# Seven products of quarter size per pair of row blocks in the output projection

### What is the reference?

```python
merged = jax.nn.sigmoid(proj[..., COL_GA:COL_GB]) * branch_a + jax.nn.sigmoid(proj[..., COL_GB:]) * branch_b
out = merged @ w_o
x_new = layer_norm(DEEPNORM_ALPHA * x + gate * out, ln_g, ln_b)
...
def layer_norm(x, g, b):
    xf = x.astype(jnp.float32)
    mu = xf.mean(-1, keepdims=True)
    var = jnp.mean(jnp.square(xf - mu), -1, keepdims=True)
    return ((xf - mu) * lax.rsqrt(var + LN_EPS) * g.astype(jnp.float32) + b.astype(jnp.float32)).astype(x.dtype)
```

### What does the change do?

Two blocks of 128 rows form a pair. Its 256 x 1024 by 1024 x 1024 product is cut into quarters (128 rows, 512 channels, 512 columns) and made with seven products of quarters instead of eight. Four of the seven left operands are sums of quarters, which GpSimd makes; four of the seven right operands are sums of quarters of `w_o`, which VectorE makes during the last supertile. Each of the seven operands on either side has its own high and low part. Three products are copied out of their bank by ScalarE before the next is added there, and VectorE joins banks and copies into the four quarters of the result (`join`). GpSimd gates the first block of each pair, VectorE the second. The rest of the layer norm is as before, with its steps for two blocks put between the splits of the next pair. The sample block is multiplied without that scheme, with the weight forms that exist: two and three products of quarters for its two halves.

```diff
+HALF_D = D // 2
+PARTS = ("11", "12", "s2", "s1", "s3", "s4", "22")
+GROUP = (("11", "12", "s4"), ("s3", "s1", "s2", "22"))
+S_AT = {"s3": 0, "s1": 1, "s2": 2, "s4": 3}
...
+        m_raw = sb("m_raw", [P, KT, 2 * P])
+        with ExitStack() as early:
+            gate_s = sb_in(early)("gate_s", [SAMP, D])
+        s_raw = sb("s_raw", [P, len(S_AT), KH, P])
+        near = sb("forms_near", [P, 3, 2, KH, P], F32R)
+        chunk_a = sb("w_o_chunk_a", [P, HALF_D], F32R)
+        far = sb("forms_far", [P, len(PARTS) - 3, 2, KH, P], F32R)
+        y, kept = sb("y_res", [P, 2, D]), sb("kept", [P, 3, HALF_D])
+        chunk_b = sb("w_o_chunk_b", [P, HALF_D], F32R)
+        x, gate_p, junk = first["x"], first["gate_p"], first["junk"]
+        ln_g, ln_b, centred = w_raw[0], w_raw[1], gates[:, :, :, :].rearrange("p r a n -> p (r a n)")[:, 0:D]
...
+        ps_p = [ctx.enter_context(nc.psum_tensor(f"ps_out{j}", [P, 512], F32)) for j in range(4)]
...
+        one, other = slice(0, P), slice(P, 2 * P)
+        quarter = {"11": m_raw[:, top_k, one], "12": m_raw[:, low_k, one], "21": m_raw[:, top_k, other], "22": m_raw[:, low_k, other]}
+        of_sum = lambda m: s_raw[:, S_AT[m]]
+        source = lambda i: of_sum(PARTS[i]) if PARTS[i] in S_AT else quarter[PARTS[i]]
+        form = lambda i: (near[:, i, 0], near[:, i, 1]) if i < 3 else (far[:, i - 3, 0], far[:, i - 3, 1])
...
+        corner = lambda k, m: raw_rows(k)[0 if m in ("11", "s2", "s1") else 1][:, left if m in ("11", "12", "s2", "22") else right]
+        set_of = lambda p: ps_p if p % 2 == 0 else ps_m
+        BANK = {"11": 0, "s2": 0, "s3": 0, "22": 0, "12": 1, "s1": 2, "s4": 3}
...
+            def product(p, i):
+                m = PARTS[i]
+                out = set_of(p)[BANK[m]]
+                pe.wait_ge(f_lo, NFORM * p + i + 1)
+                if p == 0:
+                    pe.wait_ge(wf_lo, NFORM * (KH - 1) + nth_of[m] + 1)
+                if p == 1 and i == 0:
+                    pe.wait_ge(prod_done, NF * NSUP)
+                if p >= 2:
+                    if m == "11":
+                        od.wait(pe, "c21", p - 2)
+                    elif BANK[m]:
+                        oc.wait(pe, {"12": "c11", "s1": "c22", "s4": "c12"}[m], p - 2)
+                if m in ("s2", "s3", "22"):
+                    cp.wait(pe, {"s2": "p1", "s3": "u2", "22": "u3"}[m], p)
+                hi, lo = form(i)
+                for k in range(KH):
+                    (ah, al), (bh, bl) = (hi[:, k, :], lo[:, k, :]), w_form[m, k]
+                    begin = k == 0 and m not in ("s2", "s3", "22")
+                    pe.matmul(out[:, :], ah, bl, start=begin, stop=False, skip_group_check=True)
+                    pe.matmul(out[:, :], al, bh, start=False, stop=False, skip_group_check=True)
+                    last = pe.matmul(out[:, :], ah, bh, start=False, stop=k == KH - 1, skip_group_check=True)
+                last.then_inc(p_done, 1)
...
+            def samples():
+                rows_ = slice(0, SAMP)
+                pe.wait_ge(f_lo, NFORM * NPR + 2)
+                oc.wait(pe, "c11", NPR - 2)
+                od.wait(pe, "c21", NPR - 2)
+                times(ps_p[0][rows_, :], rows_, ((0, "11"), (1, "12")), 0, True, True).then_inc(last_done, 1)
+                times(ps_p[1][rows_, :], rows_, ((0, "11"), (0, "s1"), (1, "s4")), 0, True, True).then_inc(last_done, 1)
...
+        AT_F = {0: ((0, 0), (0, 1)), 2: ((1, 0),), 3: ((1, 1),), 4: ((2, 0),), 5: ((2, 1),), 6: ((3, 0),), 7: ((3, 1),)}
...
+            def low_weights(k, g):
+                rows_free(dve, k, g)
+                (r1, r2), done = raw_rows(k), len(GROUP[1]) * k
+
+                def put(dst, a, b, op, n):
+                    tt(dst, a, b, op).then_inc(wf_sum, 1)
+                    dve.wait_ge(wf_sum, done + n)
+                if g == 1:
+                    dve.wait_ge(wf_lo, NFORM * k + len(GROUP[0]))
+                    put(r2[:, right], r2[:, right], r1[:, right], ALU.subtract, 1)
+                    put(r1[:, right], r1[:, right], r1[:, left], ALU.subtract, 2)
+                    put(r1[:, left], r2[:, right], r1[:, left], ALU.add, 3)
+                    put(r2[:, left], r2[:, left], r1[:, left], ALU.subtract, 4)
+                for m in GROUP[g]:
+                    hi, lo = w_form[m, k]
+                    dve.wait_ge(wf_hi, NFORM * k + nth_of[m] + 1)
+                    tt(lo, corner(k, m), f32(hi), ALU.subtract).then_inc(wf_lo, 1)
...
+            def low(p, i):
+                cols = slice(0, P if p < NPR else SAMP)
+                hi, lo = form(i)
+                dve.wait_ge(f_hi, NFORM * p + i + 1)
+                tt(lo[:, :, cols], source(i)[:, :, cols], f32(hi[:, :, cols]), ALU.subtract).then_inc(f_lo, 1)
...
+            def join(p, name):
+                Y, X, Z, V = set_of(p)
+                p1, u2, u3 = (kept[:, n, :] for n in range(3))
+                if name == "c11":
+                    if p:
+                        dve.wait_ge(y_out[0], 16 * p)
+                    dve.wait_ge(p_done, NFORM * p + 2)
+                    cp.wait(dve, "p1", p)
+                    ins = tt(y[:, 0, left], X[:, :], p1, ALU.add)
+                elif name == "t":
+                    dve.wait_ge(p_done, NFORM * p + 4)
+                    cp.wait(dve, "u2", p)
+                    ins = tt(y[:, 0, right], Z[:, :], u2, ALU.add)
+                elif name == "c22":
+                    if p:
+                        dve.wait_ge(y_out[1], 16 * p)
+                    cp.wait(dve, "u3", p)
+                    ins = tt(y[:, 1, right], Z[:, :], u3, ALU.add)
+                else:
+                    dve.wait_ge(p_done, NFORM * p + 6)
+                    oc.wait(dve, "t", p)
+                    ins = tt(y[:, 0, right], y[:, 0, right], V[:, :], ALU.add)
+                oc.done(ins, name)
+
+            def gate_pair(p):
+                dve.wait_ge(p_done, NFORM * p + 7)
                 dve.wait_ge(gate_const, 16)
-                if m < P:
-                    dve.wait_ge(late_const, 16 * (2 + NSEQ))
-                if b >= 2:
-                    dve.wait_ge(y_out[j], 16 * (b // 2))
-                do(tt(yj, ps_o[j][0:m].rearrange("p a n -> p (a n)"), (gate_p if m == P else gate_s)[0:m, :], ALU.mult), "gated")
-                dve.wait_ge(x_in[j], 16 * (b // 2 + 1))
-                do(sts(out=yj, in0=x[0:m, j, :], scalar=ALPHA, in1=yj, op0=ALU.mult, op1=ALU.add), "sum")
-                oa_steps.wait(dve, "total", b)
-                do(dve.tensor_scalar(mean[0:m], o_total[0:m, 0:1], -1.0 / D, None, ALU.mult), "mean")
-                if b == 0:
-                    dve.wait_ge(late_const, 16 * (2 + NSEQ))
-                else:
-                    od_steps.wait(dve, "y", b - 1)
-                do(sts(out=centred[0:m], in0=yj, scalar=mean[0:m], in1=ln_g[0:m, :], op0=ALU.add, op1=ALU.mult), "centred")
-                oa_steps.wait(dve, "squares", b)
-                do(dve.tensor_scalar(var[0:m], ssq[0:m], 1.0 / D, LN_EPS, ALU.mult, ALU.add), "var")
-                oa_steps.wait(dve, "root", b)
-                do(dve.reciprocal(rstd[0:m], o_root[0:m]), "rstd")
-                od_steps.done(sts(out=yj, in0=centred[0:m], scalar=rstd[0:m], in1=ln_b[0:m, :], op0=ALU.mult, op1=ALU.add), "y")
+                oc.wait(dve, "c12", p)
+                do(tt(y[:, 1, left], set_of(p)[0][:, :], gate_p[:, left], ALU.mult), "c21", p)
+                do(tt(y[:, 1, right], y[:, 1, right], gate_p[:, right], ALU.mult), "g1", p)
+                for j in range(2):
+                    dve.wait_ge(x_in[j], 16 * (p + 1))
+                    if j == 0:
+                        dve.wait_ge(row_gated, p + 1)
+                    do(sts(out=y[:, j, :], in0=x[:, j, :], scalar=ALPHA, in1=y[:, j, :], op0=ALU.mult, op1=ALU.add), f"sum{j}", p)
...
+            def centre(p):
+                dve.wait_ge(late_const, 32)
+                for j in range(2):
+                    oa.wait(dve, f"total{j}", p)
+                    do(dve.tensor_scalar(mean[:, j:j + 1], o_total[:, j:j + 1], -1.0 / D, None, ALU.mult), f"mean{j}", p)
+
+            def finish_pair(p):
+                for j in range(2):
+                    oa.wait(dve, f"squares{j}", p)
+                    do(sts(out=y[:, j, :], in0=y[:, j, :], scalar=mean[:, j:j + 1], in1=ln_g, op0=ALU.add, op1=ALU.mult), f"centred{j}", p)
+                    do(dve.tensor_scalar(var[:, j:j + 1], ssq[:, j:j + 1], 1.0 / D, LN_EPS, ALU.mult, ALU.add), f"var{j}", p)
+                    oa.wait(dve, f"root{j}", p)
+                    do(dve.reciprocal(rstd[:, j:j + 1], o_root[:, j:j + 1]), f"rstd{j}", p)
+                    do(sts(out=y[:, j, :], in0=y[:, j, :], scalar=rstd[:, j:j + 1], in1=ln_b, op0=ALU.mult, op1=ALU.add), f"y{j}", p)
+
+            def period(p):
+                if p:
+                    gate_pair(p - 1)
+                    low(p, 6)
+                low(p + 1, 0)
+                if p:
+                    centre(p - 1)
```

(193 more changed lines are left out.)

178 lines of the change are left out of this document (98 added, 80 removed).

### Where does the old version spend its time?

The page is one execution under the profiler, slowest core; times in us unless marked ns, Lnnn a source line. Parts: engine busy times, 40 slices in busy tenths (PEclk is TensorE's granted clock), DMA queues, the critical chain, the costliest instruction groups (busy, mean ns, idle before and its releaser), DMA issues. The chain is left out here.

```text
span 2454.4 us, 45084 instructions
## 1 busy us (share of the span) xinstructions
PE 2343.6 (95%) x16926; PEld 2069.5 (84%) x16926; DVE 1587.7 (65%) x4065; ACT 1130.4 (46%) x2381; POOL 268.3 (11%) x461
## 2 busy tenths in 40 slices
PE   5999999999999999999999999969998899999998
PEld 2777788888999999999999967648888699999886
DVE  6867676554453766767555377758996877665665
ACT  4444444444422444444444376737776533331323
POOL 0000000000121110110000000233321011111000
PEclk8999999999999999999999999989999699999999
DMA  7232323333432322233322290975565655556442
GB/s 263 95 112 95 112 101 106 105 118 108 170 101 82 101 99 92 102 117 98 112 94 98 77 370 36 338 243 153 162 189 195 203 156 181 172 159 219 141 142 99
DMA packets 231864, 350.78 MB, mean 143 GB/s; under 512 B 47830, under 2 KB 167230, under 8 KB 226400
## 3 DMA queue, kind: packets, MB, share of 16 engines
q1 hardware_dynamic: 175232, 217.09, 28.4%
q0 software_dynamic: 34400, 119.40, 12.7%
q10 hardware_dynamic: 22016, 11.40, 1.6%
HBM read 240.45 MB, written 107.39 MB: 142 GB/s over the span
## 5 line engine op out<-in xcount | busy, mean ns | idle before, releaser
L304 PE MATMUL ps_f<-m_lo,w_hi 128*128 128x272 f32 (+1 forms) x2436 | 790.0, 324 | 12.7 <-DVE m_lo L614 6.1
L304 PE MATMUL ps_f<-m_hi,w_hi 128*128 128x272 f32 (+1 forms) x2436 | 794.0, 326 | 0.0
L304 PE MATMUL ps_f<-m_hi,w_lo 128*128 128x272 f32 (+1 forms) x2436 | 785.2, 322 | 0.0
L304 PEld LDWEIGHTS ps_f<-m_lo,w_hi 128*128 128x128 f32 x2436 | 459.1, 188 | 67.6 <-issue 32.3
L304 PEld LDWEIGHTS ps_f<-m_hi,w_lo 128*128 128x128 f32 x2436 | 459.9, 189 | 37.0
L304 PEld LDWEIGHTS ps_f<-m_hi,w_hi 128*128 128x128 f32 x2436 | 459.0, 188 | 33.8
L678 DVE TENSOR_TENSOR stage<-partial,ps_f 128x512 f32<-128x512 f32 (+2 forms) x348 | 171.3, 506 | 318.8 <-PE ps_f L304 307.3
L429 ACT ACTIVATE partial<-ps_f 128x272 f32<-128x272 f32 (+1 forms) x348 | 160.8, 462 | 392.6 <-PE ps_f L304 390.9
L391 ACT ACTIVATE w_hi<-w_raw 128x512 fp32r<-128x512 f32 x348 | 213.1, 625 | 204.1 <-PE ps_f L304 128.1
L585 DVE TENSOR_TENSOR w_lo<-w_raw,w_hi 128x512 fp32r<-128x512 f32 x348 | 238.9, 687 | 85.1 <-ACT w_hi L391 81.5
L703 DVE SCALAR_TENSOR_TENSOR conv<-stage,side,conv 128x1024 f32<-128x1024 f32 x108 | 138.4, 1281 | 8.1 <-ACT conv L445 6.8
(11 more groups left out here) (531 smaller groups left out, 4433.2 us busy)
## 6 DMA issues: line engine op xcount, KB each, us to landing
w_raw<-in_w_feat SPq DMA_DIRECT2D x58, 1024.0 KB, 5.9
gates<-scratch_g_d SPq DMA_DIRECT2D x56, 256.0 KB, 3.1
z_f<-scratch_z_d ACTq DMA_DIRECT2D x13, 768.0 KB, 4.7
scratch_conv_d<-conv POOLq DMA_DIRECT2D x18, 544.0 KB, 3.0
scratch_conv_d<-conv POOLq DMA_DIRECT2D x18, 512.0 KB, 2.9
kc<-in_k_cache SPq DMA_DIRECT2D x8, 1152.0 KB, 15.0
vc<-in_v_cache POOLq DMA_DIRECT2D x8, 1152.0 KB, 16.9
w_ada<-in_w_ada SPq DMA_DIRECT2D x8, 1024.0 KB, 14.9
```

Of the source, the lines that this page charges most:

```text
L304: last = pe.matmul(out[:, 0:n], l[:, cols], r, start=start and k == 0 and nth == 0, stop=k == KH - 1 and nth == 2, skip_group_check=not start)
```

### How long did it take before?

| | before |
|---|---|
| three runs | 2463.8, 2454.89, 2463.05 us; median 2463.05 |
| the profiled execution | 2456.28 us, its span 2454.4 us |
| busy over the span | TensorE 95%, VectorE 65%, ScalarE 46%, GpSimd 11% |
| mean granted TensorE clock | 0.979 of full speed |
| last supertile of the merge | 2213.4 to 2260.0 us |
| output projection, TensorE | 2260.0 to 2445 us |
| granted clock from 2133 to 2445 us | 1.00 |
| last result on VectorE ends | 2450.6 us |

### What did the forecast say?

The prediction took VectorE to replace TensorE as the output projection's limit; its terms, -5 + 3 + 2 + 2 us and minus 1 to 3 for middle pairs, came to no change: 2462 us, range 2448 to 2478.

### Did it help?

The edit cost 1.5% of the run time.

The changed kernel took 2494.3 us (median of four runs, 2491.0 to 2499.2); the kernel before 2462.0 us beside it. The ratio is 1.0148, 95% interval 1.0128 to 1.0169: slower by some 36 us by the ratio (the two medians lie 32.3 us apart), outside the range of the prediction.

What follows compares the result with a forecast made beforehand.

Steps and rivals of the forecast that it cites:

- VectorE takes the pace over: Output projection: VectorE, not TensorE, would set the pace, at 21.4 to 21.8 us per pair, nearly what it was.
- the list of VectorE's durations: Per pair in the output projection: low parts, joins, half gates, sums, centrings, scalings and small instructions, 17.4 us of VectorE work.
- the 4 us of waits: Output projection: VectorE's chain with the other engines was to add about 4 us of waits per pair.
- GpSimd's gate adds 0.4 us: Each pair: GpSimd's 1024-column gate takes 2.4 us between last join and first sum, and adds 0.4 us.
- The strongest way to slower: Output projection: VectorE and GpSimd slow each other, a pair takes 23.5 us, about 2478 us in all; slower had 0.16.
- the sum: Whole kernel: -5 + 3 + 2 + 2 us, and minus 1 to 3 for middle pairs, taken as no change.
- The last supertile and the first copy, 2 + 3 us: Stalls in the merge's last supertile, VectorE nearly full, cost 2 us; TensorE stalls some 3 us at the first copy.
- The first and the last pair, 5 us of gain: Output projection: the first and last pair, with less VectorE work, keep most of their gain, about 5 us together.
- The tail, 1 to 2 us: End of the output projection: the last pair's finish pushes the sample rows' finish later by 1 to 2 us.
- 1 to 3 in the middle: Output projection: the pairs between first and last were to save 1 to 3 us in all.
- the 19 us of saved products: Output projection: if TensorE stayed the limit, the triples saved would sum to 28 x 0.680 = 19 us.

### Why was the prediction wrong?

The names used here: a pair of blocks is 256 rows, and its time is the distance between two pairs' first copies out of a bank. VectorE's half gate is its multiplication of 512 columns by the gate with both inputs in SBUF; its sums add the residual, and its centrings and scalings are the two passes of the layer norm, 1024 columns each. The "stage" runs from the last transposes before the last supertile to the end of the last VectorE instruction.

**Main cause.** The kernel became slower, by 1.48%, because GpSimd's new instructions read SBUF while VectorE runs instructions with two SBUF inputs, and each stands still while the other runs. VectorE's share of that in seven pairs is 24.7 us: 14 sums of 1638 ns instead of 1225, 13 centrings of 1676 and 12 scalings of 1570 instead of 1285, seven half gates of 2171 instead of 692 make 5.8 + 5.1 + 3.4 + 10.4 us. A pair took 25.3 us with GpSimd's arithmetic and 20.5 without, 33 us in seven; the other 8 us are waits that it brings along. Late row sums and late stores are among them; how the 8 us divide was not measured. The chain of waits of a pair runs through VectorE's queue, ScalarE's copy and the landing of a store, so this passes into the time. With GpSimd's row sums and gate left out of the pairs the kernel took 2460.3 us, 1.0013 times the kernel before, and all these instructions were back at their lengths. With two memsets of the same total length in place of GpSimd's gate, which write SBUF and read nothing, the half gates were back at 0.69 us and the stage was 13.8 us shorter. For the row sums there is no such run: that they block is read from the instructions' lengths beside them.

**"VectorE takes the pace over", a pair of 21.4 to 21.8 us.** Right in that TensorE loses the pace, wrong in size: a pair took 25.3 us. The failing step is the list of VectorE's durations. Every one of them came from a stretch in which GpSimd did nothing but issue transfers (1.1 us of work in 22), and was used beside some 9 us of GpSimd arithmetic per pair. The list came to 17.4 us of work; VectorE was busy for 16.8 us of a pair without GpSimd's arithmetic and for 20.8 with it. Without it a pair took 20.5 us, so the 4 us of waits that the prediction added were 1 us too many.

**GpSimd's gate adds 0.4 us.** It was taken as a wait for a result. The same kind of instruction on data that nobody reads, with nobody waiting, still cost most of it: the stage was 4.7 us shorter, against 13.8 us with two memsets in its place. The half gate beside the memsets took 0.69 us, beside the arithmetic 1.67 us. The row sums were not counted as a cost at all. Made and not used, they left the time at 1.0133 of before (1.0148 with their use; the two intervals overlap).

**The strongest way to slower.** The prediction named it: VectorE and GpSimd slow each other, a pair takes 23.5 us, 2478 us in all. It gave slower 0.16. Both the chance and the 23.5 us were too small, and for one reason: no row was asked for on what a VectorE instruction takes beside a GpSimd one. The prediction's own price for GpSimd's gate was 2.4 us; had all of it stood in VectorE's way instead of 0.4 us, the sum would have been 2 us a pair and 14 us in all longer, by an estimate from its own figures. The Trainium skill (SBUF — State Buffer, Who interferes with whom) has the rule for that: the shared ports are an exclusive lock between a VectorE instruction with two SBUF inputs and a GpSimd instruction that reads SBUF. The trace agrees: the half gate placed behind GpSimd's gate took 2.17 us for 0.69.

**The stores.** That the joins wait for the finished rows to land was not named in the sum. With constant rows stored, and so no wait, the time fell by 11 us; with GpSimd's arithmetic out of the pairs, 4.3 us of such waits were left between 2280 and 2430 us, one of 2.2 and one of 2.0 us, in just the two pairs that took 22 us where the other five took 20. In the trace a store is issued 0.3 to 0.6 us after its scaling and lands 4.2 to 5.6 us later.

**The last supertile and the first copy, 2 + 3 us.** Measured 5.1 and 3.2, and nearly the same in every run (60 to 62 us from the stage's start to the first copy). The copy was right to 0.2 us. The supertile took 52.6 us instead of 47.5. The chain of waits shows a 7.3 us landing of rows of `w_o`, after which VectorE's 28 low parts and 16 sums come in a heap and TensorE waits for banks. A part of it is the main cause once more. GpSimd makes the first pair's row sums there, and VectorE's low parts and sums of `w_o` beside them, 0.68 us and (four together) 2.86 us elsewhere, take

```profile
2246.81 2.26 DVE L3626 TENSOR_TENSOR w_tail_lo<-x_res,w_hi_ahead 128x512 fp32r<-128x512 f32 x1
2248.99 1.78 DVE L3626 TENSOR_TENSOR w_tail_lo<-x_res,w_tail_lo 128x512 fp32r<-128x512 f32 x1
...
2252.21 3.96 DVE L3615 TENSOR_TENSOR x_res<-x_res 128x512 f32<-128x512 f32 x4
```

```profile
2247.20 3.02 POOL L3916 TENSOR_TENSOR s_raw<-m_raw 128x512 f32<-128x512 f32 x2
2250.31 1.63 POOL L3916 TENSOR_TENSOR s_raw<-s_raw,m_raw 128x512 f32<-128x512 f32 x1
2252.01 1.43 POOL L3916 TENSOR_TENSOR s_raw<-m_raw,s_raw 128x512 f32<-128x512 f32 x1
```

That is 3.8 us of standing still in the changed kernel. Every run kept these row sums, so what they cost in time is not shown. The prediction had seen VectorE nearly full there and allowed too little.

**The first and the last pair, 5 us of gain.** Two pairs were to keep a saved product each, 2.7 us. In the changed kernel the first pair took 25.5 us, 3.7 more than before; without GpSimd's arithmetic in the pairs it took 19.7, 2.1 less. At the end there was nothing to gain: the sample rows' four more triples of matmuls, which the prediction mentions and leaves out of its sum, take what the last pair saves. From the last pair's third product on TensorE has 40 triples in either kernel.

**The tail, 1 to 2 us.** Measured 3.3. TensorE took 29.0 us for those 40 triples, without idle time but at a mean granted clock of 0.95, instead of 27.3 at 1.00 before. Then the last pair's finish ends only at 2487.4 us, when TensorE is just done, and the sample rows' first gate starts after it; that is the other 1.6 us.

**A near hit would have been luck.** Without GpSimd's arithmetic in the pairs the time, 2460.3 us, is within 2 us of the predicted 2462. But there seven pairs gained 8.6 us, where the prediction had some 4 to 6 (1 to 3 in the middle and 2.7 in the first); the supertile and the first copy cost 8.6 us, where it had 5; and the end cost 2.7 us, where it had a gain. The errors cancel.

**Where the 19 us of saved products went.** They are real. In a run without GpSimd's arithmetic in the pairs, without the waits for stores and with ScalarE's first copy ahead of its two totals, a pair took 19.0 to 19.4 us from the second copy on, for 21.8 before, and seven distances together 132.8 us for 152.4. But of these 19.6 us the supertile, the first copy and the tail take back most: that run was only 0.24% faster than the kernel before (ratio 0.9976), some 6 us. It still had the first pair's row sums in the supertile. In that run the copy's place and the stores changed together; what the copy's place is worth rests on the five pairs of 19.7 to 20.0 us, in which no store held VectorE up, in the run without GpSimd's arithmetic alone, against 19.0 to 19.4 with the copy first. Left open is how the 24.7 us divide exactly between gate and row sums, since taking out either shifts the other against VectorE's order.

### What carries over to other kernels?

Before work is moved to GpSimd beside a busy VectorE, list which VectorE instructions have two SBUF inputs and count GpSimd's reading time on top of them, in both directions; durations read where GpSimd was idle are lower bounds. In these runs GpSimd's memsets, which only write SBUF, and VectorE instructions with one PSUM input went free. And where a product saved on the fullest engine is bought with copies, sums and splits elsewhere, follow one round trip through all queues: here the copy that stood behind two totals was worth some 0.6 us per pair, and the weights' preparation, 5.1 us in the last supertile, ate a quarter of the gain.

### What did the runs show of the hardware?

- Exclusion is all but whole: a VectorE multiplication of 512 columns (0.69 us) that started at 2323.58 us ended 0.55 us after GpSimd's 2.78 us gate had, and a GpSimd sum of 1.28 us took 2.15 us beside a VectorE centring.
- GpSimd memsets of 1536 columns (1.39 us each) left the half gate at 0.69 us in all seven pairs, and VectorE instructions with one operand in PSUM kept their 0.68 us beside GpSimd's arithmetic.
- The granted TensorE clock was 1.00 from 2300 to 2420 us without GpSimd's arithmetic in the pairs and 0.85 to 0.98 in the changed kernel, where TensorE waited about 4 us before each third product. Some of the matmuls after such a wait start 0.43 us apart and take 632 ns for 389, at the lower level (1.2 GHz). Up to ScalarE's high part that waits for the last, the five products from the third on took 15.6 us there (2331.06 to 2346.63 us), for 14.0 in the other (2338.65 to 2352.63 us). But VectorE, which had hardly been idle, reached its gate only at 2347.60 us, so in this pair the clock cost nothing.
